# The up-projection of a ConvFFN in seven block products per pair of tiles where there were eight, with the first convolution tap on ACT and the product's split moved behind it

## The chip, the cores and the metric

The kernel runs on one core of one Trainium2 chip. Its time is the device time of one execution in microseconds (us). Before the change the median of three runs was 1114.67 us (1114.65 to 1116.45). The engines are named as the profile names them: PE is TensorE's matmul, PEld its weight load, DVE is VectorE, ACT is ScalarE, POOL is GpSimd, SP is SyncE, here only a queue of DMAs.

## The reference, cut to what matters

One layer of a diffusion backbone: a mixing part (gated linear attention and neighbourhood attention) that the change leaves alone, and then a gated ConvFFN:

```python
D_MODEL, SEQ, DEC_SEQ, D_FF, CONV_W = 1024, 128, 512, 2816, 3   # float32 throughout

def conv_ffn(h, w_up, w_conv, b_conv, w_down):
    u = h @ w_up                                   # (tokens, 1024) @ (1024, 5632)
    ch = u.shape[-1]
    u = lax.conv_general_dilated(u, w_conv[:, None, :], window_strides=(1,),
                                 padding=((CONV_W // 2, CONV_W // 2),),
                                 dimension_numbers=('NWC', 'WIO', 'NWC'),
                                 feature_group_count=ch) + b_conv
    a, g = jnp.split(u, 2, axis=-1)
    return (a * jax.nn.silu(g)) @ w_down           # (tokens, 2816) @ (2816, 1024)

h2 = rmsnorm(x, g_ffn) * (1 + sc2) + sh2
x = x + gt2 * conv_ffn(h2, w_up, w_conv, b_conv, w_down)
```

There are 640 tokens, 512 of the sample and 128 of the context. The convolution over three neighbouring tokens runs within each of the two.

## The kernel before, in words

**Layout.** Channels lie on the 128 partitions and tokens along the row: `h_hi[:, k, :]` is channel tile k (of 8) of the normalised input for all 640 tokens. Each float32 operand of a matmul is split in two fp32r parts, high and low. A product is three matmuls: high by high, high by low, low by high. Weights are split alike: SP loads a chunk of eight 128x128 blocks into one of two slots of `wraw` (line 285 on), ACT copies it to `whi` (the function `hi`, line 937), POOL subtracts to get `wlo` (the function `lo`, line 366), and PE waits for POOL's semaphore `lo_done`.

**Up-projection.** The 5632 output channels are 44 tiles, taken as 22 pairs: tile j of the a half and tile j of the g half. `project` (lines 446, 447, 451) computes one tile: 8 channel tiles k, 2 halves of 320 tokens, 3 matmuls each, so 48 matmuls of 320 columns for a tile and 96 for a pair. Two halves of a tile lie in two banks of `PJ`; a and g have a pair of banks each. Pair 0 is computed by `one_half` (lines 865 to 867) in the order in which the halves of the input come ready; the other 21 by a loop.

**Behind PE, for each pair.** ACT copies the tile out of PSUM into `ua` or `ug`, in pieces of 320, 192 and 128 tokens (lines 1192 to 1194; a gap of one zero column keeps sample and context apart). DVE applies the convolution in three instructions over 641 columns per tile: the middle tap with the bias (line 1684), the left tap (line 1687), the right tap (line 1690). ACT applies silu to `cg` (line 1196), DVE multiplies (line 1694), ACT copies the product to `act_hi` (lines 1199, 1200), DVE subtracts to get `act_lo` (lines 1698, 1700).

**Down-projection.** 22 weight chunks (`N_DOWN`) of two channel tiles by 512 outputs. For each, PE does 5 token tiles x 2 x 3 matmuls of 512 columns (`token_major`, lines 802 to 804). POOL again makes the low part of every chunk. Chunk n needs product tiles 2n and 2n+1.

**Order.** Nothing is planned at run time: each engine executes its own list in order, and semaphores hold an instruction, and with it all that stand behind it on that engine, until its inputs are there. The normalised input is made just ahead of the up-projection: DVE scales token tiles (`scaled`, lines 1620 and 1622), PE transposes them (line 879), DVE multiplies by the gain (line 1667), ACT adds the shift and rounds (line 1181), DVE takes the rest (line 1639).

## Time and profile before

| | us |
|---|---|
| median of three runs | 1114.67 |
| the profiled execution, time | 1115.78 |
| its span | 1114.0 |
| PE busy | 1056.9 (95%) |
| DVE busy | 557.1 (50%) |
| ACT busy | 386.0 (35%) |
| POOL busy | 363.8 (33%) |

Busy time is the time in which an engine executes something. It says nothing of whether the engine is the one that sets the end. In the rows of grouped instructions each group has its count, its busy time, the mean of one in ns, and the idle time ahead of it with what ended it. In the rows in order of time the first number is the start, the second the duration, and in brackets stands the idle time ahead of it and what ended it. `x2` there means that two instructions in a row are told as one.

### The profile page before, as it was taken

The numbers are of one execution on the slowest core, as the hardware profiler recorded it, in microseconds if no ns is written. First come the engines' busy times: TensorE is split into PE (matmuls) and PEld (weight loads), VectorE is DVE, ScalarE is ACT, GpSimd is POOL, SyncE is SP. The second block draws the span as 40 slices with busy tenths as digits, with TensorE's granted clock in tenths as the row PEclk, the third lists the DMA queues.
The fourth block names the chain that finished last, engine by engine and source line by source line (L and its number), as shares of the span: only waits on it lengthen the run. The fifth ranks groups of instructions, "written<-read, shape, count | busy, mean of one in ns | idle before, by whom it ended". The sixth has DMA issues, their size and how long they took to land.

```text
span 1114.0 us, 19239 instructions
## 1 busy us (share of the span) xinstructions
PE 1056.9 (95%) x7491; PEld 973.3 (87%) x7491; DVE 557.1 (50%) x859; ACT 386.0 (35%) x663; POOL 363.8 (33%) x174
## 2 busy tenths in 40 slices
PE   3689999999899999999999989999999999999998
PEld 2579999889688888999987889999999999878886
DVE  3544017996376563233254676666666666600202
ACT  5152243332566655222232343333333333211110
POOL 0136641333511331232243122333333333333331
PEclk9779999999999999999999999999999999999999
DMA  9537322121111111746634112222222222212231
GB/s 357 186 58 110 78 76 58 38 58 48 29 30 39 39 39 46 256 159 209 217 123 150 38 39 75 75 75 75 75 75 75 75 75 75 76 57 76 76 122 66
DMA packets 126583, 103.28 MB, mean 93 GB/s; under 512 B 5798, under 2 KB 102859, under 8 KB 126539
## 3 DMA queue, kind: packets, MB, share of 16 engines
q1 hardware_dynamic: 121568, 95.11, 27.4%
q0 software_dynamic: 1504, 3.15, 1.8%
q10 hardware_dynamic: 3467, 4.40, 1.1%
q8 instruction: 32, 0.52, 0.2%
q14 instruction: 12, 0.10, 0.0%
HBM read 98.18 MB, written 3.41 MB: 91 GB/s over the span
## 4 chain that ended last, share of the span: by engine, by line
PE 78%; DVE 6%; issue 5%; POOL 2%; DMA 2%; ACT 1%; SPq 0%; POOLq 0%; DVEq 0%; ACTq 0%
PE PJ L446 17%; PE PJ L451 17%; PE PJ L447 17%; PE PA L804 3%; PE PA L802 3%; PE PA L803 3%; PE PJ L804 2%; PE PJ L803 2%; PE PJ L802 2%; PE PA L740 2%; DVE A L1409 2%; PE PJ L721 2%; PE PA L699 1%; PE PA L776 1%; DMA wraw<-in_w_out_dram 1%
## 5 line engine op out<-in xcount | busy, mean ns | idle before, releaser
L366 POOL TENSOR_TENSOR wlo<-wraw,whi 128x1024 fp32r<-128x1024 f32 x117 | 296.5, 2536 | 604.6 <-ACT whi L937 604.5
L446 PE MATMUL PJ<-h_hi,whi 128*128 128x320 f32 x1328 | 407.2, 314 | 13.0 <-DVE h_lo L1285 8.7
L447 PE MATMUL PJ<-h_lo,whi 128*128 128x320 f32 x1328 | 403.7, 312 | 0.0
L451 PE MATMUL PJ<-h_hi,wlo 128*128 128x320 f32 x1328 | 305.3, 311 | 0.0
L446 PEld LDWEIGHTS PJ<-h_hi,whi 128*128 128x128 f32 x1328 | 252.6, 190 | 15.8 <-issue 10.0
L447 PEld LDWEIGHTS PJ<-h_lo,whi 128*128 128x128 f32 x1328 | 252.7, 190 | 0.0
L937 ACT ACTIVATE whi<-wraw 128x1024 fp32r<-128x1024 f32 x117 | 123.4, 1055 | 370.8 <-PE PJ L451 174.2
L451 PEld LDWEIGHTS PJ<-h_hi,wlo 128*128 128x128 f32 x1328 | 224.5, 190 | 0.0
L1684 DVE TENSOR_SCALAR cg<-ug,vec 128x641 f32<-128x641 f32 x22 | 41.2, 1872 | 32.9 <-ACT ug L1194 32.9
L802 PE MATMUL PA<-whi,act_hi 128*128 128x512 f32 x132 | 52.9, 401 | 0.0
L804 PE MATMUL PA<-whi,act_lo 128*128 128x512 f32 x132 | 52.1, 395 | 0.0
L803 PE MATMUL PA<-wlo,act_hi 128*128 128x512 f32 x132 | 52.1, 395 | 0.0
L1684 DVE TENSOR_SCALAR ca<-ua,vec 128x641 f32<-128x641 f32 x22 | 42.6, 1935 | 17.3 <-ACT ua L1194 17.3
L1196 ACT ACTIVATE cg<-cg 128x641 f32<-128x641 f32 x22 | 16.3, 742 | 96.1 <-DVE cg L1690 96.1
L1024 ACT ACTIVATE lvl<-lvl 128x2560 f32<-128x2560 f32 x9 | 21.0, 2338 | 61.7 <-DVE lvl L1387 48.9
L415 POOL TENSOR_TENSOR bias<-bias,window 128x512 f32<-128x512 f32 (+1 forms) x12 | 19.0, 1608 | 62.5 <-DVE mx_loc L1531 62.5
L1604 DVE TENSOR_TENSOR down_diag<-PJ,g_rows 128x512 f32<-128x512 f32 x4 | 2.8, 690 | 67.0 <-PE PJ L804 67.0
L803 PE MATMUL PJ<-wlo,act_hi 128*128 128x512 f32 x88 | 34.7, 395 | 0.0
L804 PE MATMUL PJ<-whi,act_lo 128*128 128x512 f32 x88 | 34.7, 395 | 0.0
L802 PE MATMUL PJ<-whi,act_hi 128*128 128x512 f32 x88 | 34.7, 394 | 0.0
L1419 DVE COPY v_tok<-PA 128x512 f32<-128x512 f32 x5 | 3.1, 682 | 59.5 <-PE PA L556 59.5
L1103 ACT ACTIVATE sc<-sc,nmx 128x512 f32<-128x512 f32 (+2 forms) x40 | 27.9, 700 | 11.3 <-DVE nmx L1534 7.3
(276 smaller groups left out, 1647.8 us busy)
## 6 DMA issues: line engine op xcount, KB each, us to landing
wraw<-in_w_up_dram SPq DMA_DIRECT2D x88, 256.0 KB, 2.9
wraw<-in_w_in_dram SPq DMA_DIRECT2D x82, 256.0 KB, 3.0
ada_rest<-in_w_ada_dram SPq DMA_DIRECT2D x32, 512.0 KB, 5.6
wraw<-in_w_down_dram SPq DMA_DIRECT2D x44, 256.0 KB, 2.8
ada_lo_half<-in_w_ada_dram SPq DMA_DIRECT2D x4, 1024.0 KB, 13.5
ada_hi_half<-in_w_ada_dram SPq DMA_DIRECT2D x4, 1024.0 KB, 10.4
wraw<-in_w_out_dram SPq DMA_DIRECT2D x16, 256.0 KB, 3.0
out_dram<-x ACTq DMA_DIRECT2D x10, 256.0 KB, 2.0
```

The lines of the kernel that those rows point to most:

```text
L366: pool.tensor_tensor(wlo[:, slot, 0:k, :], wraw[:, slot, 0:k, :], whi[:, slot, 0:k, :].bitcast(F32), ALU.subtract).then_inc(lo_done, 1)
L446: pe.matmul(out, whi[:, slot, w0 + k, :], hi(k)[:, tok], start=start and k == k0, stop=False)
L447: pe.matmul(out, whi[:, slot, w0 + k, :], lo(k)[:, tok], start=False, stop=False)
L451: mm = pe.matmul(out, wlo[:, slot, w0 + k, :], hi(k)[:, tok], start=False, stop=stop and k == k1 - 1)
L721: tr = pe.transpose(out, sc[:, s % 2, r, b * P:(b + 1) * P], ident[:, :])
L740: mm = pe.matmul(PA[64 * r:64 * r + 64, 3 * BANK:3 * BANK + P], v[:, t, col[r]:col[r] + HD], pT[:, r, b * P:(b + 1) * P], start=b == 0, st ...
L802: pe.matmul(psum(*bank), act_hi_[:, k, tok], w_hi, start=start, stop=False)
L803: pe.matmul(psum(*bank), act_hi_[:, k, tok], w_lo, start=False, stop=False)
L804: return pe.matmul(psum(*bank), act_lo_[:, k, tok], w_hi, start=False, stop=stop)
L937: act.activation(whi[:, slot, :, :], wraw[:, slot, :, :], ACT.Copy).then_inc(hi_done, 1)
L1103: act.activation(sc[:, s % 2, r, 0:n], sc[:, s % 2, r, 0:n], ACT.Exp, bias=nmx[:, s % 2, r:r + 1], accum_out=psm[:, s % 2, r:r + 1]).then_ ...
L1684: dve.tensor_scalar(o[:, :], u[:, 1:1 + n], tap(1, j + (V_W1 + first)), tap(2, j + first), ALU.mult, ALU.add)\
```

## The change

**Block products.** From pair 2 on a pair of tiles is one 2x2 block product. Its weight blocks are A11, A12 (a tile, channel tiles 0 to 3 and 4 to 7) and A21, A22 (g tile). The input's blocks are channel tiles 0 to 3 or 4 to 7 by the near (0 to 319) or far (320 to 639) tokens. Seven products P1 to P7 of 4 channel tiles x 3 matmuls of 320 columns stand for eight, in the order P1, P5, P6, P3, P7, P2, P4, each in the next of the eight PSUM banks, in a ring. The weights of P5, P6, P3 and P7 are sums: S1 = A21+A22, S2 = S1-A11, S4 = A12-S2 by DVE, S3 = A11-A21 by POOL. Each of the seven units (A11, S1, S2, S4, S3, A12, A22; 4 blocks, 512 columns) is split by itself: ACT copies the high part, POOL subtracts. Each unit has one buffer, so its next high part waits until PE has used it. The products are added up in place by DVE out of PSUM: C21, U2, U3, U4, C11 over 320 columns, C22 and C12 in two parts (192 and 128). Three sums of the input (`T_val`, `T_hi`, `T_lo`) are made once, while pairs 0 and 1 are computed; the input itself is kept in float32 (`h2f`), POOL rebuilding 384 of its 640 tokens.

**First tap on ACT.** The middle tap with the bias is an ACTIVATE over 641 columns; DVE keeps the other two taps.

**Product split.** The product goes to `prod`. Its 22 high parts (ACT) and low parts (DVE) are made at the very end of the up-projection and in the down-projection.

The SP queue loads four parts of 4 blocks per pair, into two buffers by the parity of the pair. Renamed semaphores (`x_in`, `ada_in` for `xr_in`, `ada2_in`) change no wait. The core of the diff:

```diff
+PRODUCTS = in_order([("P1", 0), ("P5", 0), ("P6", 0), ("P3", 0), ("P7", 0), ("P2", 0), ("P4", 0)], CYCLES)
+UNITS = in_order([("A22", 0), ("A11", -1), ("S1", -1), ("S2", -1), ("S4", -1), ("S3", -1), ("A12", -1)], CYCLES)
+ADDED = in_order([("C21", 1), ("U2", 0), ("U3", 0), ("U4", 0), ("C22", 0), ("C12", 0), ("C11", 0)], CYCLES)
...
@@ SP
-            with sp.Fori(0, NF) as j:
-                chunk(1, 0, w_up_v, j * 128, j * 2 + C_UP - 1)
-                chunk(0, 0, w_up_v, j * 128 + D_FF, j * 2 + C_UP)
...
+            for n in range(N_DOWN):
+                if n < 2:
+                    sp.wait_ge(lo_done, C_WIN + UNITS["A22", NF - 1])
+                wide_chunk(C_DOWN + n, n, w_dn_v, n >= 2, n % 2 ^ 1)
@@ POOL
-            with pool.Fori(0, NF) as j:
-                lo(1, j * 2 + C_UP + 1)
-                lo(0, j * 2 + C_UP + 2)
+            lo(1, C_UP + 1)
+            lo(0, C_UP + 2)
+            def first_tokens(k0):
+                span = slice(0, 3 * P)
+                pool.tensor_tensor(h2f[:, k0:k0 + 4, span], h_hi[:, k0:k0 + 4, span].bitcast(F32),
+                                   h_lo[:, k0:k0 + 4, span].bitcast(F32), ALU.add).then_inc(h2f_set, 1)
...
+            pool.wait_ge(x2_set, 2 * NT)
+            pool.wait_ge(h2lo_set, NK)
+            first_tokens(0)
+            pair1_low(1)
+            first_tokens(4)
+            pair1_low(0)
+            def unit_low(j, name, guard=None):
...
+                pool.wait_ge(hi_done, C_WIN + UNITS[name, j])
+                if guard is not None:
+                    pool.wait_ge(sum_set, SUMS[guard, j])
+                pool.tensor_tensor(unit_lo[name], value_of(j, name), unit_hi[name].bitcast(F32), ALU.subtract).then_inc(lo_done, 1)
+            def third_sum(j):
...
+                pool.wait_ge(up_ps, 2 * N_PLAIN + PRODUCTS["P7", j - 1] if j > N_PLAIN else 2)
+                pool.tensor_tensor(value_of(j, "S3"), value_of(j, "A11"), value_of(j, "A21"), ALU.subtract).then_inc(third_set, 1)
+            for c in CYCLES:
+                unit_low(c, "A22")
+                unit_low(c + 1, "A11")
+                unit_low(c + 1, "S1", guard="S2")
+                unit_low(c + 1, "S2", guard="S4")
+                third_sum(c + 1)
+                unit_low(c + 1, "S4")
+                unit_low(c + 1, "S3")
+                unit_low(c + 1, "A12")
@@ PE
-            with pe.Fori(0, NF - 1) as j:
-                pe.wait_ge(ua_set, j + 1)
-                project(1, j * 2 + (C_UP + 3), hh, hl, PJ, 0, done=up_ps)
-                pe.wait_ge(ug_set, j + 1)
-                project(0, j * 2 + (C_UP + 4), hh, hl, PJ, 1, done=up_ps)
+            pe.wait_ge(ev_set, 1)
+            project(1, C_UP + 3, hh, hl, PJ, 0, done=up_ps, whi=pair1_hi, wlo=pair1_lo)
+            pe.wait_ge(ev_set, 2)
+            project(0, C_UP + 4, hh, hl, PJ, 1, done=up_ps, whi=pair1_hi, wlo=pair1_lo)
+            def product(name, j, operand_at):
+                i = PRODUCTS[name, j] - 1
+                if i >= 8:
+                    before, j_before = order[i - 8]
+                    if before == "P1":
+                        pe.wait_ge(ev_set, 2 * N_PLAIN + j_before - N_PLAIN + 1)
+                    else:
+                        pe.wait_ge(add_set, ADDED[LAST_READ[before], j_before])
...
+                for k in range(4):
+                    pe.matmul(out, w_hi[:, k, :], b_hi[:, k, :], start=k == 0, stop=False)
+                    pe.matmul(out, w_hi[:, k, :], b_lo[:, k, :], start=False, stop=False)
+                    mm = pe.matmul(out, w_lo[:, k, :], b_hi[:, k, :], start=False, stop=k == 3)
+                mm.then_inc(up_ps, 1)
@@ ACT
+            for m in range(N_PLAIN, NF + 1):
+                unit_high(m, "A22", "P4")
+                first_tap(m - 1, 1)
+                taken(m)                       # P1 out of PSUM into ua, 320 columns
+                if m == NF - 1:
+                    for k in range(3):
+                        act_high_part(k)
+                unit_high(m + 1, "A11", "P1")
+                gate_silu(m - 1)
+                unit_high(m + 1, "S1", "P5")
+                unit_high(m + 1, "S2", "P6")
+                unit_high(m + 1, "S4", "P3")
+                unit_high(m + 1, "S3", "P7")
+                unit_high(m + 1, "A12", "P2")
...
+                if m < NF:
+                    first_tap(m, 0)
+                else:
+                    for k in range(4, 6):
+                        act_high_part(k)
+            product_done("P4", NF - 1)
+            wide_in(1)
@@ DVE
+                dve.tensor_tensor(value_of(j, name), value_of(j, x), value_of(j, y), op).then_inc(sum_set, 1)
...
+            for c in range(N_PLAIN, NF + 1):
+                if c > N_PLAIN:
+                    near_sum("C21", c - 1, "P4", ug[:, near], ug[:, near])
+                conv(c - 1, 0)                 # two SCALAR_TENSOR_TENSOR over 641 columns, second waits for the first
+                conv(c - 1, 1)
+                summed(c + 1, "S1", "P5", "A21", "A22", ALU.add)
+                if c < NF:
+                    near_sum("U2", c, "P6", ua[:, c % 2, near], tmp[:, :])
+                summed(c + 1, "S2", "P6", "S1", "A11", ALU.subtract)
+                summed(c + 1, "S4", "P3", "A12", "S2", ALU.subtract)
+                gate_product(c - 1)            # two TENSOR_TENSOR, 512 and 128 columns
+                if c < NF:
+                    near_sum("U3", c, "P7", tmp[:, :], ug[:, near])
+                    near_sum("U4", c, "P5", tmp[:, :], tmp[:, :])
+                    far_sum("C22", c, "P5", ug[:, near], ug)
+                    far_sum("C12", c, "P3", tmp[:, :], ua[:, c % 2, :])
+                    near_sum("C11", c, "P2", ua[:, c % 2, near], ua[:, c % 2, near])
+                if c == NF - 1:
+                    for k in range(3):
+                        act_low_part(k)
```

The comments in the diff are the writer's. Ahead of the loop, DVE makes the four differences of the input (`t_set`, 1280 columns each), S1, S2 and S4 of pair 2, the low parts of the differences (`t_low`), and the convolution of pair 0, one after the other.

## Rows read from the trace of the kernel before

**Rows 1.** The page: busy time of each engine, and the granted clock by slice.
```profile
PE 1056.9 (95%) x7491; PEld 973.3 (87%) x7491; DVE 557.1 (50%) x859; ACT 386.0 (35%) x663; POOL 363.8 (33%) x174
PEclk9779999999999999999999999999999999999999
```
**Rows 2.** Stretches: length, busy of PE, PEld, DVE, ACT, POOL, granted clock, DMA.
```profile
655.00:660.00 5.00, 4.32 (x19) 4.32 (x20) 4.69 (x4) 0.57 (x3) 3.20 (x2) 0.66 0.41 121
800.00:820.00 20.00, 20.00 (x139) 20.00 (x138) 13.48 (x13) 5.94 (x14) 6.78 (x3) 1.00 0.27 79
1000.00:1020.00 20.00, 20.00 (x88) 16.23 (x87) 0.00 (x0) 2.66 (x3) 6.90 (x3) 1.00 0.22 79
```
**Rows 3.** ACT in order of time: evacuation of tile a, second and twentieth round.
```profile
681.23 0.41 ACT L1192 ACTIVATE ua<-PJ 128x320 f32<-128x320 f32 x1
934.66 0.42 ACT L1192 ACTIVATE ua<-PJ 128x320 f32<-128x320 f32 x1
```
**Rows 4.** PE in order of time: pair 0's last, pair 1's first, first of down.
```profile
651.77 0.31 PE L867 MATMUL PJ<-h_hi,wlo 128*128 128x320 f32 x1
655.68 0.42 PE L446 MATMUL PJ<-h_hi,whi 128*128 128x320 f32 x1 [3.60 <-POOL wlo L366]
953.02 0.39 PE L802 MATMUL PA<-whi,act_hi 128*128 128x512 f32 x1
```
**Rows 5.** Groups by shape, 680 to 980 us (L1393: whole span).
```profile
L366 POOL TENSOR_TENSOR wlo<-wraw,whi 128x1024 fp32r<-128x1024 f32 x43 | 104.0, 2418 | 200.2 <-ACT whi L937 200.2
L1687 DVE SCALAR_TENSOR_TENSOR cg<-ug,vec,cg 128x641 f32<-128x641 f32 x20 | 17.8, 888 | 3.0 <-DVE cg L1684 3.0
L1698 DVE TENSOR_TENSOR act_lo<-ca,act_hi 128x512 f32 x21 | 14.5, 692 | 25.1 <-ACT act_hi L1200 25.1
L1700 DVE TENSOR_TENSOR act_lo<-ca,act_hi 128x128 f32 x21 | 6.0, 285 | 0.0
L1393 DVE TENSOR_TENSOR lvl<-Y 128x1280 f32<-128x1280 f32 x1 | 1.5, 1480 | 0.0
L1196 ACT ACTIVATE cg<-cg 128x641 f32<-128x641 f32 x20 | 14.8, 742 | 84.8 <-DVE cg L1690 84.8
L1199 ACT ACTIVATE act_hi<-ca 128x512 f32 x21 | 13.3, 632 | 22.7 <-DVE ca L1694 22.7
```
**Rows 6.** POOL in order of time: low parts, and one operation of 512 columns.
```profile
681.40 2.40 POOL L366 TENSOR_TENSOR wlo<-wraw,whi 128x1024 fp32r<-128x1024 f32 x1 [6.15 <-ACT whi L937]
476.68 2.42 POOL L366 TENSOR_TENSOR wlo<-wraw,whi 128x1024 fp32r<-128x1024 f32 x1 [8.67 <-ACT whi L937]
573.24 2.79 POOL L366 TENSOR_TENSOR wlo<-wraw,whi 128x1024 fp32r<-128x1024 f32 x1 [6.95 <-ACT whi L937]
591.74 5.21 POOL L427 TENSOR_TENSOR out_w<-wraw,out_w 128x1024 fp32r<-128x1024 f32 x2 [8.24 <-ACT out_w L1152]
298.94 1.27 POOL L415 TENSOR_TENSOR bias<-bias,window 128x512 f32<-128x512 f32 x1
```
**Rows 7.** DVE in order of time: what ran while POOL ran, or without.
```profile
682.22 1.94 DVE L1684 TENSOR_SCALAR ca<-ua,vec 128x641 f32<-128x641 f32 x1 [0.72 <-ACT ua L1194]
659.86 0.61 DVE L1684 TENSOR_SCALAR cg<-ug,vec 128x641 f32<-128x641 f32 x1
477.36 2.41 DVE L1575 TENSOR_TENSOR mix_lo<-t,mix_hi 128x640 f32 x1 [1.88 <-ACT mix_hi L1144]
572.94 0.83 DVE L1573 TENSOR_TENSOR t<-t,t 128x640 f32<-128x640 f32 x1
594.61 0.68 DVE L1604 TENSOR_TENSOR row_diag<-PJ,g_rows 128x512 f32<-128x512 f32 x1
```
**Rows 8.** DVE and ACT in order of time, ahead of pair 1.
```profile
637.31 0.75 DVE L1622 TENSOR_SCALAR xn<-x,x_rs 128x1024 f32<-128x1024 f32 x1
649.90 0.61 DVE L1639 SCALAR_TENSOR_TENSOR h_lo<-h_t,mod,h_hi 128x128 fp32r<-128x128 f32 x2 [0.24 <-ACT h_hi L1181]
649.89 1.28 ACT L1184 ACT_TABLE_LOAD   x1
```

More of the change, by code:

```diff
@@ L43, with in_order @@
 C_UP = C_OUT + 8
-C_DOWN = C_UP + 2 * NF
+N_PLAIN = 2
+N_UNIT = 7
+C_WIN = C_UP + 2 * N_PLAIN
+C_DOWN = C_WIN + N_UNIT * (NF - N_PLAIN)
 N_DOWN = NF
+def in_order(cycle, cycles):
+    seen = {}
+    for c in cycles:
+        for name, lag in cycle:
+            if N_PLAIN <= c - lag < NF:
+                seen[name, c - lag] = len(seen) + 1
+    return seen
+CYCLES = range(N_PLAIN - 1, NF + 1)
+PRODUCTS = in_order([("P1", 0), ("P5", 0), ("P6", 0), ("P3", 0), ("P7", 0), ("P2", 0), ("P4", 0)], CYCLES)
+UNITS = in_order([("A22", 0), ("A11", -1), ("S1", -1), ("S2", -1), ("S4", -1), ("S3", -1), ("A12", -1)], CYCLES)
+SUMS = in_order([("S1", -1), ("S2", -1), ("S4", -1)], CYCLES)
+ADDED = in_order([("C21", 1), ("U2", 0), ("U3", 0), ("U4", 0), ("C22", 0), ("C12", 0), ("C11", 0)], CYCLES)
+LAST_READ = {"P5": "C22", "P6": "U2", "P3": "C12", "P7": "U3", "P2": "C11", "P4": "C21"}
+OF = {"P1": "A11", "P2": "A12", "P3": "S4", "P4": "A22", "P5": "S1", "P6": "S2", "P7": "S3"}
 ADA_FIRST = 16
@@ new lines, in hybrid_dit_step @@
+        h2f = at("h2f", R + 79520, [NK, TOK])
+        pair1_hi = at("pair1_hi", R + 53920, [2, 8, P], F32R)
+        pair1_lo = at("pair1_lo", R + 62112, [2, 8, P], F32R)
+        ahead = at("ahead", R + 100000, [7, 4, P], F32R)
+        behind = at("behind", RAW + 8192, [7, 4, P], F32R)
+        ahead_val = at("ahead_val", R + 100000, [7, 4, P])
+        behind_val = at("behind_val", RAW + 8192, [7, 4, P])
+        raw_even = at("raw_even", R + 114336, [2, 8, P])
+        unit_hi = {"A11": ahead[:, 0], "S1": ahead[:, 1], "S2": ahead[:, 4], "A12": ahead[:, 6], "S3": behind[:, 1],
+                   "A22": behind[:, 3], "S4": behind[:, 5]}
@@ new lines, in hybrid_dit_step @@
+        unit_lo = {"A11": ahead[:, 2], "S1": ahead[:, 3], "S2": ahead[:, 5], "A12": behind[:, 0], "S3": behind[:, 2],
+                   "S4": behind[:, 6], "A22": behind[:, 4]}
+        tmp = at("tmp", RAW + 8192 + 7 * 2048, [HALF])
+        first_hi = at("first_hi", R + 100000, [8, P], F32R)
+        first_lo = at("first_lo", R + 104096, [8, P], F32R)
+        act_early = at("act_early", R + 114336, [3, TOK], F32R)
+        act_mid = at("act_mid", R + 12960, [12, TOK], F32R)
+        act_late = at("act_late", H + 12288, [7, TOK], F32R)
@@ new lines, in raw_part, with value_of, act_high @@
+        def raw_part(j, name):
+            half, k0 = {"A11": (1, 0), "A12": (1, 4), "A21": (0, 0), "A22": (0, 4)}[name]
+            return (wraw if j % 2 else raw_even)[:, half, k0:k0 + 4, :]
+        def value_of(j, name):
+            if name[0] == "A":
+                return raw_part(j, name)
+            return {"S1": ahead_val[:, 3], "S2": ahead_val[:, 5], "S3": behind_val[:, 2], "S4": behind_val[:, 6]}[name]
+        def act_high(k):
+            return act_early[:, k, :] if k < 3 else act_mid[:, k - 3, :] if k < 15 else act_late[:, k - 15, :]
@@ L894, in _ @@
+            order = list(PRODUCTS)
+            for j in range(N_PLAIN, NF):
+                product("P1", j, None)
+                product("P5", j, 1)
+                product("P6", j, 2)
+                product("P3", j, None)
+                product("P7", j, 3)
+                product("P2", j, None)
+                product("P4", j, 4)
             for n in range(N_DOWN):
@@ new lines, in first_tap @@
+            def first_tap(j, b):
+                if j >= N_PLAIN:
+                    act.wait_ge(add_set, ADDED["C21" if b else "C11", j])
+                else:
+                    act.wait_ge(ev_set, 2 * j + b + 1)
+                act.wait_ge(prod_set, j)
+                u, o, first = (ug, cg, NF) if b else (ua[:, j % 2, :], ca, 0)
+                act.activation(o[:, :], u[:, 1:1 + n_], ACT.Identity, scale=tap(1, j + V_W1 + first), bias=tap(2, j + first))\
+                   .then_inc(tap_set, 1)
@@ L1203, in y_out @@
+            product_done("P4", NF - 1)
+            wide_in(1)
+            for k in range(6, 8):
+                act_high_part(k)
+            wide_in(2)
+            for k in range(8, 12):
+                act_high_part(k)
             def y_out(e):
```

348 lines of the change are left out of this document (266 added, 82 removed).

## The prediction

> **What bounds the kernel now.** First the page: PE is busy for 1056.9 of 1114.0 us and the others for half of that or less [rows 1]. Then the stretches: in the up-projection PE is busy for all of 20 us at full granted clock, with DVE at 13.5, ACT at 5.9 and POOL at 6.8 us [rows 2]. The same piece of work recurs on ACT at 681.23 and, 18 pairs later, at 934.66, so a pair takes 253.43/18 = 14.08 us [rows 3], or 0.1467 us for each of its 96 matmuls. PE has no wait in the loop: from 655.68 to the first matmul of the down-projection at 953.02 [rows 4] there are 297.3 us, and 21 x 14.08 is 295.7. Up to here PE alone sets the time, and POOL's 200.2 us of idle time ahead of its 43 lows [rows 5] costs nothing.
>
> Last, and most important for this change, POOL and DVE in order of time side by side. A DVE instruction from SBUF that starts while POOL subtracts doesn't end before POOL has. The middle tap starts at 682.22 inside POOL's 681.40 to 683.80 and ends at 684.16; with POOL idle it takes 0.61 instead of 1.94 us. `mix_lo` (two SBUF inputs) starts at 477.36, POOL ends at 479.10, it ends at 479.77, 0.67 us later [rows 6, 7]. It goes the other way too: POOL's low at 573.24 meets a DVE instruction that ends at 573.77 and takes 2.79 in place of 2.40. But a DVE instruction with one input from PSUM runs under POOL at its full speed: 0.68 us at 594.61, inside POOL's 591.74 to 596.95 [rows 6, 7]. So the two exclude each other where DVE reads SBUF twice. Before, that costs DVE two waits a pair, and DVE has the room.
>
> **PE.** A pair becomes 7 x 12 = 84 matmuls of the same 320 columns: 84 x 0.1467 = 12.32 us, 1.76 less; over 20 pairs 35.2 us. That is the whole gain.
>
> **DVE, for one pair.** Prices [rows 5]: SCALAR_TENSOR_TENSOR of 641 columns 0.89; TENSOR_TENSOR 0.285 at 128 and 0.69 at 512 columns, so 0.49 at 320 and 0.35 at 192; 0.15 where one waits for the one before it. Four taps 4 x 1.04 = 4.2; S1, S2, S4 2.2; U2 0.5; the gated product 0.9; U3, U4, C11 1.8; C22 and C12 in two parts each 1.4; and the middle tap, now on ACT, on which the next taps wait: bound from silu's row, 0.74 [rows 5], with handovers 0.94. As one ring, from tap to tap: 11.9 us. By itself that would just hide beside 12.32.
>
> **POOL, for one pair.** Seven lows and S3: eight operations of 512 columns where there were two of 1024. One of 512 took 1.27 us in a series [rows 6], half of 2.42 is 1.21; I take 1.24, so 9.9 us. By itself that hides as well.
>
> **Together they don't.** Of DVE's instructions the four taps, three sums and the product read SBUF twice. What they need the port for is what came after POOL's end above, 0.67 us for 640 columns, so 0.53 for 512: 4 x 0.67 + 3 x 0.53 + 0.67 = 4.9 us. With POOL's 9.9 that makes 14.9 us a pair of things that can't overlap, more than the 14.08 of before. That is the floor, reached only if the port is never free. Following the order of the lists (0 is the end of DVE's S2, all else has its weights and products in time) the walk is: POOL S1 low to 1.34; DVE's S4 waits for it, to 1.87; product's first part 2.5; POOL S2 low 3.7; product's second part 3.85. Now DVE works from PSUM, freely: U3 4.3, U4 4.95, C22 5.65, C12 6.35, C11 7.0, tap on ACT 7.85. Beside that POOL: S3 sum 4.95, S4 low 6.2, S3 low 7.45, A12 low 8.65. First tap instruction waits from 7.95, ends 9.32; POOL A22 low 10.52; second 11.19; POOL A11 low 12.4; third 13.07, fourth 14.1; S1 14.7, U2 15.1, S2 15.75. Four POOL operations hide under the PSUM part, four stand in DVE's ring. Who gets the port when both ask (at the product's second part, at the third tap instruction) no row decides; if DVE wins both, it is about 1.2 less, 14.6. I take 15.5, nearer to the walk. PE is not the limit then: P6 waits for C22 of the pair before (its bank) at 5.65, the rest follows at 1.76 each and ends well ahead. ACT adds 7 high parts of 0.63, two taps, silu and one evacuation, 7.1 us, and is late nowhere. DMAs: each of four parts per pair has more than ten us; hidden.
>
> **POOL's price, weighed.** The two recorded ends above (0.36 and 0.67 us ahead of DVE's) say that POOL's spans are real here [rows 6, 7]. The Trainium skill (Perfetto Trace Analysis, GPSIMD Engine Instruction) holds reported POOL durations to be unreliable and wants start-to-start spacing. By that rule the pair at 591.74 gives 2.6 per 1024 columns, an estimate of 1.3 per 512, and the ring would be half a us longer, the time some 10 us higher. I stay with the ends.
>
> **Ahead of the loop.** POOL's `first_tokens(0)` (1536 columns, 1.5 x 2.4 = 3.6 us) starts when the last residual is done, at about 637.0, and so takes the port before DVE's `scaled` at 637.31 [rows 8]: it, the next and PE's transposes come 2.7 us late. POOL's low of pair 1 (2.4) and `first_tokens(4)` (3.6) then stand in front of DVE's last four low parts: the end of these goes from 650.5 [rows 8] to about 657.3. Behind it come the first difference of 1280 columns (1.48 [rows 5]), its high part (ACT, 1.3 from twice 0.63) and the evacuation (0.9), with the table load of 1.28 [rows 8] beside DVE: pair 1 starts at 661.6 instead of 655.68, although the 3.60 us wait for weights [rows 4] goes. Then DVE has to do, before its loop: four differences 5.9, three sums 2.2, four low parts 5.9, pair 0's taps 4.2 and product 0.9, 19.1 us from 657.7 on, with some 10.7 us of gaps and port waits (POOL's 2.4 and six of 1.24 in between). Its loop starts at 687.5; PE could have started P1 at 675.7. Bounds of this head: 0 if POOL finds gaps, 8 us more if each POOL operation blocks.
>
> **The end.** 19 rounds of 15.5 lead to 982.0; the last has no sums and one low, 10.5; two low parts of the product 1.6: the down-projection starts at 994.1 instead of 953.0, +41.1. Its chunk 0 takes 30 matmuls at 20/88 us [rows 2], 6.8, to 1000.9. Chunk 1's weights stand on ACT behind silu of the last pair: from 994.1 the third low part 0.8, C21 0.65, taps 4.3, silu 0.85, two high parts of 640 columns 1.5, the weights' high 1.1 and low 2.5: 1005.8, with handovers 1006.1: a wait of 5.2. Later chunks have 6.8 us for 4 high parts (3.0) and 1.06 on ACT: hidden. Sum: 1115.8 + 41.1 + 5.2 = 1162.1 for the profiled execution's own time, which is 1.1 above the median: 1161.
>
> **Rivals.**
> A. The port doesn't decide, PE does: ring 12.3. For it: DVE's 11.9 and POOL's 9.9 fit singly. Against: every POOL operation with a DVE one beside it in these rows. Head +0, end +7: 1114.7 - 35.2 + 7 = 1087. It is right from a ring below 13.3 on (20 x 14.08 less head, end): faster. Chance 0.12, with 0.02 beside it for a ring near 13.7, within 0.2% (about what a measurement here can tell from no change).
> B. Handovers all fall well: ring at or just under the floor, 14.5 to 14.9: 12 to 20 us less, 1141 to 1149, less the better head 1126. Chance 0.20.
> C. ACT or the clock joins in. PE now waits about 3 us a pair. After the 3.60 us wait at 655.68 the granted clock was 0.66 over 5 us and PE did 19 matmuls there against 34 at full clock [rows 2, 4]; that is partly the 1.2 GHz level. If products come late enough that DVE waits for them, the ring is 16.5 to 17: 1181 to 1190. Chance 0.09. The Trainium skill (TensorE: Matmul & The Clock Gate, Part 1) says that the clock is gated to half when PE was not busy; by it PE would take up to 24.6 us a pair until it is busy again, and that alone would put the time beyond this range; I give that no chance of its own, since PE that works all the time gets the clock back, as it has at 800 us.
> D. The forecast: ring 15.2 to 16.2, 1145 to 1180. Chance 0.57.
>
> **Chances and range.** Faster 0.12, same 0.02, slower 0.86. The range 1126 to 1182 leaves out A, the middle and most of C.
>
> **What would show it.** Of the changed kernel: rounds of DVE (C11 to C11) at 15.5 us and not 12.3; PE's matmuls 84 per round with waits on POOL's lows or DVE's sums; taps of 1.2 to 2 us on average where 0.89 is their own time, while the sums out of PSUM stay at 0.49; POOL's operations at 1.24 or longer; `scaled` at about 641; the first down matmul near 993 and a wait of 5 us for chunk 1. Wrong would be: taps at 0.9 us beside a working POOL, a round of 12.3, or DVE idle on ACT.

## The result and the profile after

The changed kernel took 1157.32 us (median of four runs, 1155.14 to 1158.24) against 1114.66 (1113.99 to 1116.45) of the kernel before on the same chip: a ratio of 1.0377 [1.0358, 1.0396], slower by 42.7 us. The prediction was 1161.0.

| us | before | after |
|---|---|---|
| span of the profiled execution | 1114.0 | 1155.9 |
| one pair of tiles | 14.08 | 15.54 |
| first matmul of pair 1 | 655.68 | 659.27 |
| first matmul of the down-projection | 953.02 | 990.67 |

The page of the kernel after, busy time of each engine and granted clock by slice, to be read against [rows 1]:

```profile
PE 1038.7 (90%) x7251; PEld 944.2 (82%) x7251; DVE 691.8 (60%) x1055; ACT 439.7 (38%) x681; POOL 524.9 (45%) x296
PEclk9789999999999999999999899999999999999999
```

PE is busy for 18 us less and has 240 matmuls less (20 pairs by 12), yet the span grew by 42: what PE no longer does has become waiting, and more. The stretch in the middle of the up-projection and the one around the start of the down-projection (columns as in [rows 2]):

```profile
800.00:820.00 20.00, 15.51 (x101) 14.51 (x99) 18.80 (x23) 8.04 (x13) 16.62 (x11) 1.00 0.19 54
980.00:1000.00 20.00, 13.90 (x67) 11.73 (x65) 18.22 (x28) 11.07 (x16) 5.46 (x3) 0.91 0.24 79
```

Where PE had no gap in 20 us before [rows 2], it now stands for 4.5 of 20, and DVE and POOL are busy for 18.8 and 16.6. The share of DVE over the whole span, 60%, hides that: it is an average over stages. The length of a round, from ACT's evacuation of the first product, in rounds 17 apart:

```profile
700.00 0.42 ACT L1435 ACTIVATE u_all<-PJ 128x320 f32<-128x320 f32 x1
964.16 0.41 ACT L1435 ACTIVATE u_all<-PJ 128x320 f32<-128x320 f32 x1
```

264.16/17 = 15.54 us, 1.46 more than 14.08 [rows 3]; over 20 pairs that is 29.2 of the 42.7 us. (Of the rest, 3.6 lie ahead of pair 1's first matmul and 4.9 between it and the start of the down-projection outside the even rounds; the rest lie behind that start.) What a round consists of, the instructions of DVE in order of time (start, duration, and in brackets the idle time ahead):

```profile
799.98 0.69 DVE L2022 TENSOR_TENSOR behind_val<-raw_even,ahead_val 128x512 f32<-128x512 f32 x1
800.59 1.76 DVE L2003 TENSOR_TENSOR prod<-ca,cg 128x512 f32<-128x512 f32 x1
802.27 1.38 DVE L2004 TENSOR_TENSOR prod<-ca,cg 128x128 f32<-128x128 f32 x1
803.58 0.48 DVE L2039 TENSOR_TENSOR u_all<-tmp,PJ 128x320 f32<-128x320 f32 x1
...
806.07 1.08 DVE L2039 TENSOR_TENSOR u_all<-u_all,PJ 128x320 f32<-128x320 f32 x2
807.55 1.68 DVE L1993 SCALAR_TENSOR_TENSOR ca<-u_all,vec,ca 128x641 f32<-128x641 f32 x1 [0.40 <-ACT ca L1398]
809.26 1.80 DVE L1996 SCALAR_TENSOR_TENSOR ca<-u_all,vec,ca 128x641 f32<-128x641 f32 x1
810.99 1.91 DVE L1993 SCALAR_TENSOR_TENSOR cg<-u_all,vec,cg 128x641 f32<-128x641 f32 x1
812.94 0.89 DVE L1996 SCALAR_TENSOR_TENSOR cg<-u_all,vec,cg 128x641 f32<-128x641 f32 x1
```

And those of POOL in the same stretch:

```profile
800.02 3.48 POOL L535 TENSOR_TENSOR ahead<-ahead_val,ahead 128x512 fp32r<-128x512 f32 x2 [3.36 <-DVE ahead_val L2022]
803.47 1.32 POOL L543 TENSOR_TENSOR behind_val<-raw_even 128x512 f32<-128x512 f32 x1
804.75 2.53 POOL L535 TENSOR_TENSOR behind<-behind_val,behind 128x512 fp32r<-128x512 f32 x2
807.25 1.29 POOL L535 TENSOR_TENSOR behind<-raw_even,ahead 128x512 fp32r<-128x512 f32 x1
808.51 1.88 POOL L535 TENSOR_TENSOR behind<-raw_even,behind 128x512 fp32r<-128x512 f32 x1
810.34 1.88 POOL L535 TENSOR_TENSOR ahead<-wraw,ahead 128x512 fp32r<-128x512 f32 x1
```

Read the two side by side, end against end. The first part of the product ends at 802.35 and its second part, which takes 0.28 by itself, at 803.65. The second ends 0.15 us after POOL's second low of the round at 803.50. The tap of 807.55 ends at 809.23, 0.69 after POOL's 808.54; the next at 811.06, 0.67 after POOL's 810.39; the third at 812.90, 0.68 after 812.22. The fourth meets no POOL instruction and takes 0.89.

POOL is held up as well, in four of its seven lows: the first two (3.48 us together) and the two of 1.88, where 1.29 is the time of one alone. Between 812.22 and 815.57 it is idle, waiting for DVE's next sum (the idle 3.36 us in brackets, which recur each round), and it has no other gap: a round is POOL's eight operations in a row, 12.20 us, and this one wait. In the wait DVE ends its third tap and does its fourth, S1, U2 and S2.

From 803.58 to 807.15 DVE works with one input from PSUM: eight sums at their own speed under a working POOL. The blocked instructions of a round on DVE are five, the two parts of the product and three taps; by their means over 17 rounds they add 1.07 (1756 against 684 ns), 1.09 (1378 against 285), 0.78, 0.91 and 1.03 (1674, 1802 and 1915 against 890): 4.9 us. Without them a round of DVE would be 15.54 - 4.9 = 10.65 us, below PE's 12.32.

What PE waits for, by group over 264 us (count, busy, mean, then the idle time ahead of the group and what ended it):

```profile
L1044 PE MATMUL PA<-T_hi,ahead 128*128 128x320 f32 x68 | 22.5, 331 | 23.1 <-DVE u_all L2047 12.7 <-POOL ahead L535 10.3
L1044 PE MATMUL PJ<-T_hi,ahead 128*128 128x320 f32 x68 | 22.5, 331 | 22.8 <-POOL ahead L535 11.5 <-DVE u_all L2047 11.3
```

Per round 1.4 us for the bank that C22 reads (L2047), which product P6 needs next, and 1.3 for the low part of S1 (L535), which P5 needs: PE stands for both engines of the same ring. At the head and at the end, DVE's scaling and its loop's first tap, and then PE's first matmuls of pair 1, of the down-projection and of its chunk 1:

```profile
637.37 3.72 DVE L1925 TENSOR_SCALAR xn<-x,x_rs 128x1024 f32<-128x1024 f32 x1
684.07 1.93 DVE L1993 SCALAR_TENSOR_TENSOR ca<-u_all,vec,ca 128x641 f32<-128x641 f32 x1
```

```profile
659.27 0.60 PE L573 MATMUL PJ<-h_hi,pair_hi 128*128 128x320 f32 x1 [2.00 <-ACT u_all L1377]
990.67 0.76 PE L929 MATMUL PA<-first_hi,act_early 128*128 128x512 f32 x1 [5.32 <-DVE prod_lo L2065]
1001.33 0.51 PE L929 MATMUL PA<-whi,act_early 128*128 128x512 f32 x1 [2.12 <-POOL wlo L443]
```

The scaling takes 3.72 in place of 0.75 us [rows 8], beside a POOL instruction of 3.48 us that begins at 637.06, 0.3 us ahead of it. The down-projection starts 37.65 us later than before [rows 4], and the 4.3 us that are left to the 41.9 between the two spans fall behind that.

### The profile page after: what moved, and what is told of

The parts are those of the page before. It is cut to its first block, busy times and chain, and to the rows that moved or that the text cites. A ratio compares the mean times of both kernels' runs of the same rounds, so it can differ in the third digit from the quotient of the medians.

```text
span 1155.9 us, 18631 instructions
## 1 busy us (share of the span) xinstructions
PE 1038.7 (90%) x7251; PEld 944.2 (82%) x7251; DVE 691.8 (60%) x1055; ACT 439.7 (38%) x681; POOL 524.9 (45%) x296
## 4 chain that ended last, share of the span: by engine, by line
PE 55%; DVE 31%; issue 5%; ACT 3%; POOL 1%; DVEq 0%; ACTq 0%
PE PJ L573 8%; PE PJ L578 8%; PE PJ L574 8%; DVE ca L1996 3%; DVE ca L1993 3%; DVE cg L1993 3%; PE PA L929 3%; PE PA L931 3%; PE PA L930 3%; DVE prod L2003 3%; PE PJ L929 3%; PE PJ L931 3%; PE PJ L930 3%; DVE ahead_val L2022 2%; DVE prod L2004 2%
## 5 line engine op out<-in xcount | busy, mean ns | idle before, releaser
L443 POOL TENSOR_TENSOR wlo<-wraw,whi 128x1024 fp32r<-128x1024 f32 x74 | 196.1, 2652 | 379.7 <-ACT whi L1102 281.3
L573 PE MATMUL PJ<-h_hi,whi 128*128 128x320 f32 x656 | 204.0, 319 | 9.1 <-DVE h_lo L1588 8.2
L574 PE MATMUL PJ<-h_lo,whi 128*128 128x320 f32 x656 | 200.7, 314 | 0.0
L578 PE MATMUL PJ<-h_hi,wlo 128*128 128x320 f32 x656 | 151.9, 313 | 0.0
L573 PEld LDWEIGHTS PJ<-h_hi,whi 128*128 128x128 f32 x656 | 126.2, 192 | 11.6 <-issue 9.5
L574 PEld LDWEIGHTS PJ<-h_lo,whi 128*128 128x128 f32 x656 | 126.1, 192 | 0.0
L578 PEld LDWEIGHTS PJ<-h_hi,wlo 128*128 128x128 f32 x656 | 112.0, 192 | 0.0
L535 POOL TENSOR_TENSOR ahead<-ahead_val,ahead 128x512 fp32r<-128x512 f32 x40 | 70.4, 1780 | 64.5 <-DVE ahead_val L2022 64.5
L535 POOL TENSOR_TENSOR behind<-behind_val,behind 128x512 fp32r<-128x512 f32 x40 | 51.2, 1300 | 4.4 <-ACT behind L1422 4.4
L1993 DVE SCALAR_TENSOR_TENSOR ca<-u_all,vec,ca 128x641 f32<-128x641 f32 x22 | 36.5, 1660 | 7.6 <-ACT ca L1398 7.6
L1996 DVE SCALAR_TENSOR_TENSOR ca<-u_all,vec,ca 128x641 f32<-128x641 f32 x22 | 38.7, 1760 | 0.8
```

The source lines that it names most:

```text
L443: pool.tensor_tensor(wlo[:, slot, 0:k, :], wraw[:, slot, 0:k, :], whi[:, slot, 0:k, :].bitcast(F32), ALU.subtract).then_inc(lo_done, 1)
L535: pool.tensor_tensor(unit_lo[name], value_of(j, name), unit_hi[name].bitcast(F32), ALU.subtract).then_inc(lo_done, 1)
L573: pe.matmul(out, whi[:, slot, w0 + k, :], hi(k)[:, tok], start=start and k == k0, stop=False)
L574: pe.matmul(out, whi[:, slot, w0 + k, :], lo(k)[:, tok], start=False, stop=False)
L578: mm = pe.matmul(out, wlo[:, slot, w0 + k, :], hi(k)[:, tok], start=False, stop=stop and k == k1 - 1)
L1993: dve.scalar_tensor_tensor(out=o[:, :], in0=u[:, 0:n], scalar=tap(0, j + V_W0 + first), in1=o[:, :], op0=ALU.mult, op1=ALU.add).then_inc(c ...
```

## The experiments

The theory that they test: POOL and DVE share an access to SBUF that one holds for as long as its instruction reads, and the sum of what both need of it sets the round. The sum by the prediction's prices, 1.24 us for a POOL instruction of 512 columns, 0.67 for a DVE one of 640 and 0.53 for one of 512, is 8 x 1.24 + 4 x 0.67 + 3 x 0.53 + 0.67 = 14.86 us for the kernel after (14.9 in the prediction). Rivals: the wait of PE for C22's bank, single waits that another order would remove, ACT, and the time for the head.

**e1: no reads of SBUF by POOL in the lows.** Left out: the low parts of the units' weights, which are zero for pairs 2 to 21. Everything else, waits included, stays.

```diff
-                pool.tensor_tensor(unit_lo[name], value_of(j, name), unit_hi[name].bitcast(F32), ALU.subtract).then_inc(lo_done, 1)
+                pool.memset(unit_lo[name].bitcast(F32), 0.0).then_inc(lo_done, 1)
```

> The seven low parts of each pair's weight units are not subtracted but set to zero by POOL with a memset of the same 512 columns (so the low-part products of pairs 2 to 21 are left out of the result); all waits, and S3's sum on POOL, stay. POOL then reads SBUF in one operation a pair instead of eight. Theory (POOL's reads and DVE's two-SBUF-input instructions exclude each other): the taps fall to 0.89 us each, the product to 0.69 and 0.28, the round from 15.54 to PE's 12.3 to 12.6 us, the time by about 20 x 3.1 = 60 us to 1093 to 1100. Rival (DVE's list with its handovers to ACT, or PE's banks, needs 15.5 by itself): taps get shorter but the round stays over 15, time 1145 or more.

Measured: 1089.91 us (two runs, 1089.06 and 1090.77), ratio to the kernel before 0.9771 [0.9750, 0.9791] (all ratios of this section are to the kernel before, on the same chip as the run). That is 3 us below the range expected. A stretch of the loop, DVE and then POOL:

```profile
803.83 0.68 DVE L2003 TENSOR_TENSOR prod<-ca,cg 128x512 f32<-128x512 f32 x1
808.97 0.89 DVE L1993 SCALAR_TENSOR_TENSOR ca<-u_all,vec,ca 128x641 f32<-128x641 f32 x1
821.29 0.89 DVE L1993 SCALAR_TENSOR_TENSOR ca<-u_all,vec,ca 128x641 f32<-128x641 f32 x1
```

```profile
804.03 0.53 POOL L535 MEMSET ahead<- 128x512 f32 x1 [0.83 <-DVE behind_val L2022]
809.51 0.53 POOL L535 MEMSET behind<- 128x512 f32 x1 [1.36 <-ACT behind L1422]
```

A round is 821.29 - 808.97 = 12.32 us, PE's own 84 matmuls, and PE is busy for all of 20 us. The memset of 804.03 begins within the product of 803.83 and takes its 0.53 all the same, where a low in that place took 1.75; the product takes 0.68. So it is with the memset of 809.51 in the tap of 808.97, which takes 0.89. POOL at work that only writes neither waits nor blocks here. POOL's instructions are also shorter (0.53), and that no DVE instruction waits for them says little by itself; this run alone doesn't tell the shared access from POOL's length, e3 does. With the lows relieved no other part of the new order (C22's bank, ACT, the split product, seven high parts) is late: rival A's 1087 is where the kernel would have gone, and the kernel after is 67 us behind this run, of which 20 rounds shorter by 3.22 make 64.

**e2: the product as one instruction.** One wait for the shared access in place of two. Left out: the zero column between sample and context is multiplied with the rest, so the context's products stand one column off.

```diff
-                dve.tensor_tensor(prod[:, j, 0:SAMPLE], ca[:, 0:SAMPLE], cg[:, 0:SAMPLE], ALU.mult)
-                dve.tensor_tensor(prod[:, j, SAMPLE:TOK], ca[:, SAMPLE + 1:n], cg[:, SAMPLE + 1:n], ALU.mult).then_inc(prod_set, 1)
+                dve.tensor_tensor(prod[:, j, :], ca[:, 0:TOK], cg[:, 0:TOK], ALU.mult).then_inc(prod_set, 1)
```

> The gated product as one instruction of 640 columns instead of 512 and 128 (the context's columns then come out shifted by one, that part of the result is changed). DVE then meets POOL once there and not twice. If the round is DVE's list plus its single waits, the second part's wait of 1.1 us goes and with it 22 us: 1135. If the port itself is nearly full (14.9 us of exclusive work in a round of 15.54), POOL's later operations shift forward and wait for, or block, the taps instead: round 15.2 to 15.6, time 1150 to 1158. I hold the second.

Measured: 1152.03 us (four runs), ratio 1.0324 [1.0306, 1.0343], as the second of the two expectations has it; a round is 260.11/17 = 15.30 us. By group, over 250 us:

```profile
L2003 DVE TENSOR_TENSOR prod<-ca,cg 128x640 f32<-128x640 f32 x16 | 30.2, 1890 | 0.0
...
L1996 DVE SCALAR_TENSOR_TENSOR cg<-u_all,vec,cg 128x641 f32<-128x641 f32 x17 | 30.7, 1804 | 0.6
```

The product takes 1.89 in place of 1.76 + 1.38, which saves 1.2 us, and only 0.24 of it arrives: the fourth tap, free before (0.89), now waits (1.80). The removed wait comes back as another one, with the sum unchanged.

**e3: ca in PSUM.** The a tile's convolution is accumulated in two banks of `PA`; its two taps on DVE and the product then have one input from SBUF. The ring of the products has six banks in place of eight, which tests the wait for C22's bank from the other side.

```diff
+RING = [("PA", 0), ("PA", 1), ("PJ", 0), ("PJ", 1), ("PJ", 2), ("PJ", 3)]
+        ca_sbuf, ca_banks = ca, PA[:, 2 * BANK:2 * BANK + TOK + 1]
+        def ca_of(j):
+            return ca_banks if j < NF - 1 else ca_sbuf[:, :]
-                if i >= 8:
-                    before, j_before = order[i - 8]
+                if i >= 6:
+                    before, j_before = order[i - 6]
```

> The convolved a tile (ca) lies in two PSUM banks, and the products go round in six banks instead of eight. Two of the four taps and the product then have one input from SBUF and one from PSUM; nothing else changes. Theory: port work falls from 14.9 to 9.9 + 2 x 0.67 + 3 x 0.53 = 12.8 us, a walk gives a round of 13.0 to 13.8; time 1107 to 1123; taps on ca 0.89 beside a working POOL, taps on cg still about 1.9. Rival (it is POOL's mere activity, or any DVE instruction, or PE's banks): ca's taps stay at 1.7, round 15.5 or longer because of fewer banks, 1155 to 1180.

Measured: 1117.88 us (ten runs), ratio 1.0026 [1.0015, 1.0037]; a round is 230.78/17 = 13.58 us. DVE, and POOL in the same stretch:

```profile
803.44 0.89 DVE L2001 SCALAR_TENSOR_TENSOR PA<-u_all,vec,PA 128x641 f32<-128x641 f32 x1 [1.41 <-ACT PA L1406]
804.36 0.89 DVE L2004 SCALAR_TENSOR_TENSOR PA<-u_all,vec,PA 128x641 f32<-128x641 f32 x1
805.16 1.92 DVE L2001 SCALAR_TENSOR_TENSOR cg<-u_all,vec,cg 128x641 f32<-128x641 f32 x1
...
811.22 0.68 DVE L2011 TENSOR_TENSOR prod<-PA,cg 128x512 f32<-128x512 f32 x1
```

```profile
803.84 1.30 POOL L541 TENSOR_TENSOR behind<-wraw,ahead 128x512 fp32r<-128x512 f32 x1
805.09 1.30 POOL L541 TENSOR_TENSOR behind<-wraw,behind 128x512 fp32r<-128x512 f32 x1
...
810.65 3.04 POOL L541 TENSOR_TENSOR ahead<-ahead_val,ahead 128x512 fp32r<-128x512 f32 x2 [2.43 <-DVE ahead_val L2030]
```

This is the cleanest row of the study. The same DVE instruction on the same number of columns, beside the same kind of POOL subtraction: 0.89 us with its second input in PSUM (803.44 and 804.36, under POOL's 803.84), 1.92 with it in SBUF (805.16, under POOL's 805.09; it ends 0.69 after POOL's 806.39). 39.4 us come back, and 20 rounds that are 1.96 shorter make 39.2. It also speaks against C22's bank as the cause: with two banks fewer the rounds got shorter. By the prediction's prices the sum is now 8 x 1.24 + 2 x 0.67 + 3 x 0.53 = 12.85, and 13.58 was measured, 0.73 above; after has 15.54 against 14.86.

**e4: head order.** POOL waits until the token tiles have been scaled before it rebuilds `h2f`.

```diff
-            pool.wait_ge(x2_set, 2 * NT)
+            pool.wait_ge(x2n_set, NT)
```

> POOL starts its first rebuilding of 1536 columns after DVE's last scaled instruction and not before it. Theory: DVE's scaled at 637.37 takes 0.75 instead of 3.72, PE's transposes come 2.7 to 3.0 us earlier, and the down-projection starts 1.5 to 3 us earlier: 1154.5 to 1156. Rival: the delay is taken up again by pair 1, where DVE's own list is the limit: no change, 1157.

Measured: 1156.96 us (four runs), ratio 1.0371 [1.0353, 1.0388]: no difference from the kernel after, the rival of this run. DVE's scaling and its loop's first tap, and PE's first matmul of pair 1:

```profile
637.97 0.75 DVE L1925 TENSOR_SCALAR xn<-x,x_rs 128x1024 f32<-128x1024 f32 x1
684.26 1.92 DVE L1993 SCALAR_TENSOR_TENSOR ca<-u_all,vec,ca 128x641 f32<-128x641 f32 x1
```

```profile
658.36 0.42 PE L573 MATMUL PJ<-h_hi,pair_hi 128*128 128x320 f32 x1 [0.78 <-ACT u_all L1377]
```

The scaling takes 0.75 again, pair 1 starts 0.9 us earlier, and the loop starts at 684.26 in place of 684.07. The delay that the prediction put first in the head was real and worth nothing. In the trace DVE is 2.2 us ahead at 640.91 (the gain multiplications, 643.08 in the kernel after). It loses 1.3 of them at once: POOL's 3.48 us, pushed back to 640.17, now block DVE's first low part, which takes 1.75 in place of 0.42. The last 0.9 go at DVE's sum S1, which starts at 657.62 behind a wait of 1.33 us for PE, and at 657.31 without a wait in the kernel after.

**e5: another order on POOL, on top of e3.** S3's sum goes ahead of S2's low, so that S3's high part and the first tap on ACT come earlier; in e3 DVE waits 1.4 us a round for that tap.

```diff
+                third_sum(c + 1)
                 unit_low(c + 1, "S2", guard="S4")
-                third_sum(c + 1)
```

> The kernel with ca in PSUM, and POOL sums S3 ahead of S2's low part instead of behind it. In that kernel DVE waits 1.41 us a round for the a tile's first tap on ACT, and ACT stands in its list at S3's high part, which waits for that sum. Theory (after the port the order of the lists is next): S3's high part 1.2 us earlier, the tap's wait falls to about 0.9, round 13.0 to 13.1 instead of 13.57, time 1107 to 1110. Rival (the port's 12.8 us of exclusive work already fills the round with the handovers): what the tap gains is lost on cg's taps, round 13.4 to 13.6, 1114 to 1118.

Measured: 1115.76 us (ten runs) against 1115.65, ratio 0.9999 [0.9989, 1.0009]; a round is 228.46/17 = 13.44. By group, over 230 us, of e5:

```profile
L2030 DVE TENSOR_TENSOR ahead_val<-wraw 128x512 f32<-128x512 f32 x9 | 16.0, 1782 | 0.0
...
L2001 DVE SCALAR_TENSOR_TENSOR PA<-u_all,vec,PA 128x641 f32<-128x641 f32 x17 | 15.1, 891 | 6.2 <-ACT PA L1406 6.2
```

The same wait in e3:

```profile
L2001 DVE SCALAR_TENSOR_TENSOR PA<-u_all,vec,PA 128x641 f32<-128x641 f32 x17 | 15.1, 890 | 23.8 <-ACT PA L1406 23.8
```

DVE's wait for ACT fell from 23.8/17 = 1.40 to 0.36 us a round, and the first sum S1 went from 0.68 to 1.78: a microsecond saved, a microsecond lost, 0.14 left. The stall on ACT was only where the ring's slack showed: in e3 DVE's wait for ACT (802.03 to 803.44) stands beside a POOL that works without a gap, and POOL's list with its one wait is the whole round.

**e7: the first tap back on DVE**, in the kernel after.

```diff
+                dve.tensor_scalar(o[:, :], u[:, 1:1 + n], tap(1, j + V_W1 + first), tap(2, j + first), ALU.mult, ALU.add)\
+                   .then_inc(tap_set, 1)
```

> The changed kernel with the first tap given back to DVE as a TENSOR_SCALAR of 641 columns ahead of the two others. If what rules the round is DVE's list plus waits for POOL, each tap costs 0.61 and one gap of 0.15, up to 1.9 where POOL runs, and the handover to ACT (0.95) goes for the a tile: round 16.0 to 17.5, time 1167 to 1195. Rival (ACT's handovers are what holds the round): it gets shorter, below 1157.

Measured: 1178.09 us (two runs), ratio 1.0561 [1.0538, 1.0583]; a round is 279.25/17 = 16.43 us. Two of the new instructions, and the stretch around them:

```profile
814.86 0.61 DVE L1989 TENSOR_SCALAR ca<-u_all,vec 128x641 f32<-128x641 f32 x1
819.06 1.58 DVE L1989 TENSOR_SCALAR cg<-u_all,vec 128x641 f32<-128x641 f32 x1
```

```profile
800.00:820.00 20.00, 17.61 (x109) 16.98 (x108) 19.20 (x23) 5.07 (x9) 16.06 (x11) 0.91 0.19 56
```

So the tap on ACT saves some 20 us in this kernel (19.8 when each is taken against the kernel before on its own chip): a round is 0.9 us longer without it. This part of the change does help. The second of the rows is blocked although it reads only one tensor from SBUF, as the middle tap of the kernel before is [rows 7]. And PE's granted clock, 1.00 in this stretch of the kernel after, is 0.91 here, so partly the lower of its two levels, 1.2 GHz: PE's matmuls take 17.6 us although there are only 109. But PE still stands for 2.4 of 20 us and DVE is busy for 19.2, so it isn't PE at this clock that sets the round.

**e8 and e9: the way to a faster kernel.** e8 is e5 with the high part of the second down-projection chunk ahead of the last silu on ACT:

```diff
+                if m == NF:
+                    product_done("P4", NF - 1)
+                    wide_in(1)
...
-            product_done("P4", NF - 1)
-            wide_in(1)
```

> The kernel with ca in PSUM and S3's sum early, and the high part of the second weight chunk of the down-projection placed ahead of the last silu on ACT instead of behind it. Theory: PE's wait of 1.98 us for that chunk's low part goes, of which POOL's low gives back up to 0.5 by blocking DVE's last taps: 1.5 us faster than the kernel without it, 1105 to 1109, and so faster than the kernel before (1114.8). Rival: the low parts of the product become the late ones at that place, no change.

Measured: 1113.13 us (eleven runs) against 1115.65, ratio 0.9978 [0.9968, 0.9988]. That misses the 1105 to 1109 expected, and so does the reason. In the two profiled executions PE waits 3.22 and 0.78 us for the two chunks in e5, 2.94 and 2.02 in e8. The wait of 0.78 ended with POOL's low part of the weights, the one of 2.02 with DVE's low part of the product (L2074): the rival came true at that place. What is 2.8 us shorter is chunk 0 itself, 7.06 against 9.90 us, and these stretches (the first of e5, the second of e8) show the granted clock behind the first wait:

```profile
951.00:956.00 5.00, 5.00 (x13) 3.89 (x13) 4.12 (x7) 1.75 (x3) 0.00 (x0) 0.50 0.17 64
951.00:956.00 5.00, 4.90 (x22) 3.74 (x20) 4.30 (x3) 1.42 (x2) 2.78 (x1) 1.00 0.07 7
```

13 matmuls at the lower level, 22 at the full clock. So between these two executions most of the difference is the clock behind one wait; why it was granted in e8 after a wait nearly as long is open.

e9 is e8 with S3's sum on DVE, right behind U3, in place of POOL. If DVE's length were the limit, that would lose; if the sum of the shared access is, it wins, since the instruction needs it for 0.53 us there and for 1.24 on POOL (prices of the prediction).

```diff
-                third_sum(c + 1)
+            def third(j):
+                product_done("P7", j - 1)
+                dve.wait_ge(pair_in[j % 2], 64 * (j // 2))
+                dve.tensor_tensor(value_of(j, "S3"), value_of(j, "A11"), value_of(j, "A21"), ALU.subtract).then_inc(third_set, 1)
...
+                    third(c + 1)
```

> The fastest kernel so far (ca in PSUM, S3's sum early, second chunk's high part early; round 13.43 us) with S3's sum on DVE, right behind U3, instead of on POOL. Theory (what fills the round is the port): exclusive work falls from 12.8 to 12.8 - 1.24 + 0.53 = 12.1 us, round 12.8 to 13.1, time 1103 to 1108. Rival (DVE's own list with its waits is the ring, and POOL's operation there cost nothing since DVE works from PSUM at that time): DVE gets 0.7 us more work, and waits for POOL's low at that place, round 13.6 to 14.8, time 1116 to 1140.

Measured: 1102.45 us (four runs, 1101.08 to 1103.09) against 1114.43, ratio 0.9891 [0.9874, 0.9907], just below the range expected. The page, the stretch in the middle, two evacuations 17 rounds apart, and the moved sum:

```profile
PE 1030.9 (94%) x7251; PEld 941.7 (86%) x7251; DVE 638.6 (58%) x1075; ACT 440.2 (40%) x681; POOL 486.1 (44%) x276
```

```profile
800.00:820.00 20.00, 19.41 (x130) 18.89 (x129) 18.73 (x33) 10.53 (x17) 15.15 (x11) 1.00 0.37 105
```

```profile
707.98 0.41 ACT L1442 ACTIVATE u_all<-PJ 128x320 f32<-128x320 f32 x1
926.03 0.42 ACT L1442 ACTIVATE u_all<-PA 128x320 f32<-128x320 f32 x1
```

```profile
804.92 0.69 DVE L2102 TENSOR_TENSOR behind_val<-raw_even 128x512 f32<-128x512 f32 x1
```

218.05/17 = 12.83 us a round, 0.6 less than e8's 13.43, with one instruction more on DVE. In POOL's list the two sides of the trade can be seen: S3's sum, some 1.3 us, is gone, and the first two lows take 3.60 together where e3 has 3.04, since the second now waits for the moved sum. PE is busy for 19.4 of 20 us. Of this kernel e3's change of memory gave the largest part. It is 12.0 us (1.1%) faster than the kernel before and 54.9 than the kernel after; e8 was ahead of the kernel before by 0.2% only.

The rounds of all against the sum of the shared access by the prediction's prices:

| | POOL + DVE, us | sum | measured |
|---|---|---|---|
| after | 8 x 1.24 + 4.94 | 14.86 | 15.54 |
| e2 | the same, one wait fewer | 14.86 | 15.30 |
| e3, e5 | 8 x 1.24 + 2.93 | 12.85 | 13.58, 13.44 |
| e9 | 7 x 1.24 + 3.46 | 12.14 | 12.83 |
| e1 | 1 x 1.24 + 4.94 | 6.2 (PE 12.32) | 12.32 |

Where POOL's lows read SBUF, these rounds lie 0.44 to 0.73 us above the sum. (e7 isn't in the table: how long its two added taps need the access no row shows.) POOL's one wait of a round shows where most of that excess is. While POOL waits for S2, DVE also does U2, which reads PSUM and moves everything behind it by 0.39 us, and POOL starts 0.14 us behind the end of S2; in both times nobody uses the shared access. So U2 in another place of DVE's list would be the next thing to try; no run did. e9 is near to PE's 12.32, but PE isn't its limit: POOL's wait of 2.43 us is there as in e3, and PE still stands for 0.6 of 20 us.

The Trainium skill (SBUF — State Buffer, section "SBUF: two separate sides") calls the pair of ports that DVE and GpSimd share an exclusive lock, not a split of bandwidth, and names as one of the cases that collide a DVE instruction with two SBUF inputs against a GpSimd instruction that reads SBUF. The traces agree: 0.89 us for DVE and 0.53 for the memset beside each other (e1), 0.89 with one input in PSUM (e3), 1.92 with both in SBUF (e3).

## Why the prediction was right, step by step

**The cause.** "Together they don't": right, and shown from two sides. e1 takes POOL's reads away, e3 one of DVE's inputs, and each time the round falls below that of the kernel before (14.08), with the same number of instructions.

**The round**, 15.5 forecast and 15.54 measured, is partly luck. The own work of DVE's ring was put too high: 11.9, measured 10.65, since instructions follow each other more closely than with the 0.15 us of a handover that the prediction puts between them: four unblocked taps take from 808.97 to 812.41 in e1, 3.4 us where 4.2 was forecast. What the waits add was put too low: 15.75 - 11.9 = 3.85 by the walk, measured 4.9. The two errors cancel. The walk blocked S4's sum, the second part of the product and three taps. In the trace S4's sum starts 0.04 us ahead of POOL and isn't blocked (0.69 us), the low of S1 waits instead, both parts of the product are blocked, and the first three taps. The two places that it left open, the product's second part and the third tap, both went to POOL; that excludes the 14.6 of its other branch. (That branch could not have stood beside the prediction's own floor of 14.9 in any case.)

**POOL's price.** 1.24 forecast; where it meets nothing, 1.25 to 1.28 from one start to the next (803.47 to 808.51) and 1.27 to 1.32 by the durations; 1.88 where it is held up. By the ends of the spans, a blocked DVE instruction ends 0.67 to 0.69 us after the recorded end of POOL's at each of the three taps above, as `mix_lo` in [rows 6, 7]. The 10 us more that the prediction worked out by the rule of the Trainium skill on POOL's spans (Perfetto Trace Analysis, GPSIMD Engine Instruction) did not come: starts and durations differ by 0.05 us at most here, and the round is 15.54 and not 16.

**ACT.** The tap takes 0.91 instead of 0.74, and DVE waits 0.40 a round for it: small, but not the nothing that "late nowhere" says. Its gain against DVE is 0.9 us a round (e7).

**The head.** The scaling was to end late by 2.7 us; it took 3.0 longer. But pair 1 starts at 659.27, not 661.6, and the loop at 684.07, not 687.5: 3.4 us too pessimistic. The step that is off is the sum of delays in a line: DVE's last low part ends at 655.8 and not 657.3, and from the first difference of 1280 columns at 655.72 to the loop it takes 28.4 us where 29.8 were added up, with 2.9 of them a wait for ACT's high part (682.66) that the sum doesn't name. e4 shows the same from the other side: a delay taken out of the front went in two later places, against POOL and in a wait for PE.

**The end.** The down-projection starts at 990.67, not 994.1, which is the head's 3.4 carried along. Chunk 1 waits 2.1 us, not 5.2: chunk 0 itself takes 8.5 us, not 6.8, and so covers part of it, and chunk 1 is ready 10.7 us behind the start where 12.0 were forecast. The granted clock behind the 5.32 us wait was 0.66, between the two levels of 1.2 and 2.4 GHz, as the stretches of five us show:

```profile
990.00:995.00 5.00, 4.33 (x13) 3.47 (x14) 4.93 (x7) 0.92 (x1) 0.00 (x0) 0.66 0.32 108
1001.00:1006.00 5.00, 4.67 (x20) 3.80 (x21) 5.00 (x4) 1.84 (x3) 3.23 (x2) 1.00 0.45 154
```

13 matmuls in the 4.33 us from 990.67 on at a mean of 0.66, against 20 in 4.67 us at full clock. The two together, 1.7 + 2.1, are 1.4 less than the 5.2 forecast. With the 3.4 of the head that is 4.8 us too much; the sum of the prediction had 46.3 us for the profiled execution, and between the two spans lie 41.9, so 4.4 less.

**The rivals.** A (PE sets the time) fell, and e1 gives its value: 1089.9 against its 1087. B fell: the port is never so well shared; every kernel in which POOL's lows read SBUF stays 0.44 us or more above the sum. C's clock took part only at the two waits of head and end; in the loop it was 1.00 throughout (700 to 964 us), though PE stood for 4.5 of the 20 us shown. It was lower in the loops of two other runs, 0.93 in e7 with its round of 16.43 us and 0.95 in e2 with one of 15.30, shorter than that of the kernel after; so the length of the round doesn't decide it, and what does stays open.
